# The second block's norms and turns of both merged halves, tile by tile beside the output projection

### What does this kernel compute?

```python
def second_block(x, ...):
    n = _rmsnorm(h, pre_mix_gain[l])
    proj = jnp.einsum('bsd,dc->bsc', n, w_in[l])
    ...
    a_out = _spatial_gating(a_u, a_v, ...)            # (1, 1024, 512)
    b_out = _forgetting_attention(q, k, v, f, b_f)    # (1, 1024, 512), 8 heads of 64
    merged = jnp.concatenate([_rmsnorm(a_out, out_norm_a_gain[l]),
                              _rmsnorm(b_out, out_norm_b_gain[l])], axis=-1)
    mix = jnp.einsum('bsc,cd->bsd', merged, w_out[l])
    h = h + _rmsnorm(mix, post_mix_gain[l])
    n2 = _rmsnorm(h, pre_ffn_gain[l])
    ...                                               # gated MLP, norm, residual
```

### Which lines change?

`turn_b`, `turn_a` and the three barriers around them are gone. ScalarE takes the squares of the gated half during attention (one tile after every fourth of the first 32 items) and those of the attention half in its last 16 items, the last tile's behind it. GpSimd takes each tile's root by an addition and a power, instead of VectorE's 15 short operations for all tiles; the last four weight tiles of the projection are split behind the roots. Scaling (VectorE), turning (TensorE), high part (ScalarE) and low part (VectorE) go tile by tile, both halves together. TensorE turns tile i + 1 ahead of projection step i of the first column half, and waits there for tile i's low parts. ScalarE and VectorE empty the steps of that half between their tiles' work. `o2` is stored by column instead of by row tile, so that the high part `mbh` can overwrite it; `xs_m` lies over the values of attention. The gain rows are loaded before attention, and SyncE's loads for the MLP start once the last tile is scaled.

```diff
@@ -1623,7 +1623,7 @@
                 nc.scalar.activation(self.ex[:, n % 3, m, 0:w], src, ACT.Exp, bias=negmax[:, n % 3, m:m + 1],
                                      accum_out=psum_l[:, n % 3, m:m + 1]).then_inc(self.s[f"exp{m}"], 1)
 
-        def act(self, act):
+        def act(self, act, beside=None):
             self.act_exp(act, 0)
             self.act_exp(act, 1)
             if self.maps == 2:
@@ -1634,6 +1634,8 @@
                         self.evacuate(act, nc.scalar.copy, b)
                 if n + 2 < len(self.items):
                     self.act_exp(act, n + 2)
+                if beside:
+                    beside(act, n)
 
         def dve_max(self, v, n, link):
             w = self.ncols(self.items[n][1])
@@ -1673,8 +1675,12 @@
                 v.wait_ge(self.s["exp0"], n + 1)
                 link(v.reciprocal(rl[:, n % 3, 0:1], psum_l[:, n % 3, 0:1]))
             v.wait_ge(self.s["pv"], self.first[n + 1])
-            v.tensor_scalar(self.out[:, i, h * self.dv:(h + 1) * self.dv], self.obank(n), rl[:, n % 3, 0:1],
-                            None, ALU.mult).then_inc(self.s["o_out"], 1)
+            if self.maps == 2:
+                dst = self.out[:, i, h * self.dv:(h + 1) * self.dv]
+            else:
+                c = i * P + (h % 2) * self.dv
+                dst = self.out[:, h // 2, c:c + self.dv]
+            v.tensor_scalar(dst, self.obank(n), rl[:, n % 3, 0:1], None, ALU.mult).then_inc(self.s["o_out"], 1)
 
         def dve(self, v, link):
             N = len(self.items)
@@ -2171,22 +2177,95 @@
     bfc = at("bfc", [NH2, 2], F32, 3136)
     onecol = at("onecol", [P, 1], F32, 3168)
     negc = at("negc", [P, NH2, SEQ], F32, O_X)
-    o2 = at("o2", [P, NT, HALF], F32, O_X + 32768)
+    o2 = at("o2", [P, 4, SEQ], F32, O_X + 32768)
     ex2 = at("ex2", [P, 3, 1, SEQ], F32, O_X + 49152)
     at2 = at("at2", [P, 3, 4, P], F32, O_H + 73728)
     att2 = Attention("att2", q2, k2, v2, o2, NH2, ST, 0, 1, ex2, at2, bias=negc)
-    mbh = at("mbh", [P, 4, SEQ], F32R, O_X)
-    mbl = at("mbl", [P, 4, SEQ], F32R, O_X + 16384)
-    mah = at("mah", [P, 4, SEQ], F32R, O_X + 32768)
-    mal = at("mal", [P, 4, SEQ], F32R, O_X + 49152)
+    mah = at("mah", [P, 4, SEQ], F32R, O_X)
+    mal = at("mal", [P, 4, SEQ], F32R, O_X + 16384)
+    mbh = at("mbh", [P, 4, SEQ], F32R, O_X + 32768)
+    mbl = at("mbl", [P, 4, SEQ], F32R, O_X + 49152)
     gb_m = at("gb_m", [P, D], F32, O_H + 32768)
     junk_m = at("junk_m", [P, HALF], F32, O_H + 36864)
-    xs_m = at("xs_m", [P, 2, D], F32, O_H)
+    xs_m = at("xs_m", [P, 2, 2, HALF], F32, O_H + 40960)
     gains_a, gains_b = io["out_norm_a_gain_2"][0], io["out_norm_b_gain_2"][0]
-    turn_b = Turn("turn_m", NT, lambda i: o2[:, i, :], 1, HALF, gb_m[:, HALF:D], xs_m,
-                  lambda b, lo: (mbl if lo else mbh)[:, b:b + 4, :], lambda i: i * P)
-    turn_a = Turn("turn_m", NT, lambda i: au[:, i, :], 1, HALF, gb_m[:, 0:HALF], xs_m,
-                  lambda b, lo: (mal if lo else mah)[:, b:b + 4, :], lambda i: i * P, turn=1)
+    m_sq, m_rooted = sem("turn_m_sq"), t1_rooted
+    m_scaled, m_turned, m_hi, m_lo = (sem("turn_m_" + n) for n in ("scaled", "turned", "hi", "lo"))
+    M_BANKS = [(1, 2), (4, 5), (6, 7)]
+
+    def act_m_square(act, i, part):
+
+        n = i if part else NT + i
+        if n:
+            act.wait_ge(m_sq, n)
+        if not part:
+            act.wait_ge(att2.s["o_out"], len(att2.items) - 2 * NT + 2 * i + 2)
+        src = au[:, i, :] if part else o2[:, :, i * P:(i + 1) * P]
+        junk = junk_m[:, :] if part else junk_m[:, :].rearrange("p (k c) -> p k c", k=4)
+        nc.scalar.activation(junk, src, ACT.Square, accum_out=stat[:, i, part:part + 1]).then_inc(m_sq, 1)
+
+    def act_beside_att2(act, n):
+
+        if n < 4 * NT and n % 4 == 3:
+            act_m_square(act, n // 4, 1)
+        last = n - (len(att2.items) - 2 * NT)
+        if last >= 3 and last % 2 == 1:
+            act_m_square(act, (last - 3) // 2, 0)
+
+    def pool_m_root(pool, i, part):
+        n = i if part else NT + i
+        pool.wait_ge(m_sq, n + 1)
+        nc.gpsimd.tensor_scalar(tmpa[:, i, part:part + 1], stat[:, i, part:part + 1], 1.0 / HALF, EPS,
+                                ALU.mult, ALU.add).then_inc(root_eps, 1)
+        eps_added[0] += 1
+        pool.wait_ge(root_eps, eps_added[0])
+        nc.gpsimd.tensor_tensor(rst[:, i, part:part + 1], tmpa[:, i, part:part + 1], mhalf[:, 0:1], ALU.pow)\
+            .then_inc(m_rooted, 1)
+
+    def dve_m_scale(v, i):
+        for part in range(2):
+            v.wait_ge(m_rooted, N1 + (i if part else NT + i) + 1)
+            if i >= 2:
+                v.wait_ge(m_turned, 2 * (i - 2) + part + 1)
+            if part:
+                dst, src, gain = xs_m[:, i % 2, 1, :], au[:, i, :], gb_m[:, 0:HALF]
+            else:
+                dst, gain = (t.rearrange("p (k c) -> p k c", k=4) for t in (xs_m[:, i % 2, 0, :], gb_m[:, HALF:D]))
+                src = o2[:, :, i * P:(i + 1) * P]
+            v.scalar_tensor_tensor(dst, src, rst[:, i, part:part + 1], gain, ALU.mult, ALU.mult).then_inc(m_scaled, 1)
+
+    def pe_m_turn(pe, i):
+        for part in range(2):
+            pe.wait_ge(m_scaled, 2 * i + part + 1)
+            for k in range(4):
+                t = pe.transpose(ps[:, M_BANKS[i % 3][part], k * P:(k + 1) * P],
+                                 xs_m[:, i % 2, part, k * P:(k + 1) * P], ident[:, :])
+            t.then_inc(m_turned, 1)
+
+    def pe_m_ahead(pe, i):
+
+        if i == 0:
+            pe_m_turn(pe, 0)
+        if i + 1 < NT:
+            pe_m_turn(pe, i + 1)
+        pe.wait_ge(m_lo, 2 * (i + 1))
+
+    def m_views(i, part):
+        c = slice(i * P, (i + 1) * P)
+        hi, lo = (mah, mal) if part else (mbh, mbl)
+        return ps[:, M_BANKS[i % 3][part], :].rearrange("p (k c) -> p k c", k=4), hi[:, :, c], lo[:, :, c]
+
+    def act_m_hi(act, i):
+        for part in range(2):
+            src, hi, lo = m_views(i, part)
+            act.wait_ge(m_turned, 2 * i + part + 1)
+            nc.scalar.copy(hi, src).then_inc(m_hi, 1)
+
+    def dve_m_lo(v, i):
+        for part in range(2):
+            src, hi, lo = m_views(i, part)
+            v.wait_ge(m_hi, 2 * i + part + 1)
+            v.tensor_tensor(lo, src, hi.bitcast(F32), ALU.subtract).then_inc(m_lo, 1)
 
 
     GLU0 = STEP_V + N1
@@ -2198,7 +2277,7 @@
         + [("a", U_V2, i) for i in range(NT)]
     OUT2_0 = PLAN2_0 + len(plan2)
 
-    def pe_out(pe, base, units, xa, xb, apart, turns):
+    def pe_out(pe, base, units, xa, xb, apart, turns, ahead=None):
 
         for h in range(2):
             for i in range(NT):
@@ -2221,6 +2300,8 @@
                     if last:
                         pe.drain().then_inc(w_free, 1)
                     return mm
+                if h == 0 and ahead:
+                    ahead(pe, i)
                 pe_step(pe, n, work)
                 if h == 1 and i >= 3:
                     if i < NT - 1:
@@ -2330,7 +2411,7 @@
 
 
     K = {n: i + 1 for i, n in enumerate((
-        "ssm", "att1", "turn_o", "glu", "split_y", "qkv2", "att2", "turn_b", "turn_a"))}
+        "ssm", "att1", "turn_o", "glu", "split_y", "qkv2"))}
 
     def col(ap):
         return ap.rearrange("(m p) -> p m", p=P)
@@ -2413,7 +2494,7 @@
         sp.wait_ge(f_c, 1)
         sp.dma_start(cd, fl_a[:, :]).then_inc(cst, 16)
         sp_weights(sp, U_Q2, len(stream))
-        sp.wait_ge(met, 3 * K["turn_a"])
+        sp.wait_ge(m_scaled, 2 * NT)
         sp_beside_out(sp, 2, mlp2)
         mlp2.sp(sp)
         mlp2.sp_last_down(sp)
@@ -2447,7 +2528,11 @@
             if i >= 2:
                 post[1].pool_root2(pool, i - 2)
         mlp1.down_over(pool)
-        pool_weights(pool, u, len(stream))
+        pool_weights(pool, u, len(stream) - 4)
+        for part in (1, 0):
+            for i in range(NT):
+                pool_m_root(pool, i, part)
+        pool_weights(pool, len(stream) - 4, len(stream))
         pool_beside_out(pool, 2, mlp2)
         mlp2.pool(pool)
         mlp2.pool_down_lo(pool, NF - 1)
@@ -2532,12 +2617,7 @@
         pe_plan(pe, plan2, PLAN2_0, (xh, xl), xk, mix)
         done()
         att2.pe(pe)
-        done()
-        turn_b.pe(pe)
-        done()
-        turn_a.pe(pe)
-        done()
-        pe_out(pe, OUT2_0, U_O2, (mah, mal), (mbh, mbl), False, post[2])
+        pe_out(pe, OUT2_0, U_O2, (mah, mal), (mbh, mbl), False, post[2], pe_m_ahead)
         mlp2.pe(pe, out_emptied(OUT2_0), lambda pe, i: None)
 
     @block.scalar
@@ -2622,18 +2702,18 @@
         act.wait_ge(cst, 16)
         for h in range(NH2):
             act.dma_start(negc[:, h, :], rowb(cd[h])).then_inc(tile_in[h], 16)
-        att2.act(act)
-        done()
         load(act, "gb_m", gb_m[:, 0:HALF], rowb(gains_a))
         load(act, "gb_m", gb_m[:, HALF:D], rowb(gains_b))
-        turn_b.act(act, junk_m)
-        done()
-        turn_a.act(act, junk_m)
-        done()
-        load_gains(2)
-        for i in range(NT):
```

(27 more changed lines are left out.)

### What did one profiled run look like?

How to read it: one execution, slowest core, us unless ns; L and a number is a source line. 1 busy time by engine, 2 the same in 40 slices (tenths; PEclk the granted TensorE clock), 3 DMA queues, 4 the chain that set the end, 5 groups by cost and what they waited for, 6 DMA issues and landing times.

```text
span 2691.2 us, 33052 instructions
## 1 busy us (share of the span) xinstructions
PE 2446.8 (91%) x11846; PEld 1984.9 (74%) x11846; DVE 1493.4 (55%) x2116; ACT 797.6 (30%) x1512; POOL 1117.1 (42%) x835
## 2 busy tenths in 40 slices
PE   8998877489799999999989998885979999999996
PEld 8976654377688888888868886774868888888885
DVE  5984656344555565555673411664256565555556
ACT  4321344513422222222232002443242222222222
POOL 3210120016355566555674442000446655565553
PEclk8998899589999999999999999996999999999999
DMA  5446400012211111111152112001121111111113
GB/s 139 132 127 175 141 32 1 4 55 75 78 47 47 58 55 50 47 47 58 47 188 61 47 55 98 1 1 47 55 86 59 47 47 51 58 55 47 47 59 141
DMA packets 177347, 179.49 MB, mean 67 GB/s; under 512 B 39752, under 2 KB 139976, under 8 KB 177248
## 3 DMA queue, kind: packets, MB, share of 16 engines
q1 hardware_dynamic: 171376, 163.96, 19.8%
q10 hardware_dynamic: 5872, 14.22, 1.6%
HBM read 147.65 MB, written 30.49 MB: 66 GB/s over the span
## 4 chain that ended last, share of the span: by engine, by line
PE 80%; DVE 7%; ACT 5%; issue 3%; DMA 2%; POOL 2%; SPq 0%; ACTq 0%; POOLq 0%; DVEq 0%
PE ps L267 22%; PE ps L268 22%; PE ps L269 22%; PE ps L1546 3%; PE ps L1576 3%; PE ps L1562 2%; ACT ex L1623 2%; DVE hbuf L513 1%; PE ps L562 1%; DMA msb<-ssm_lags 1%; DVE hbuf L2045 1%; PE ps L1551 1%; PE ps L2528 1%; PE ps L2480 1%; PE ps L436 1%
## 5 line engine op out<-in xcount | busy, mean ns | idle before, releaser
L2045 DVE TENSOR_TENSOR hbuf<-hbuf,ps 128x1024 f32<-128x1024 f32 x320 | 390.6, 1221 | 252.4 <-PE ps L269 232.0
L207 POOL TENSOR_TENSOR wgt<-raw,ones 128x512 fp32r<-128x512 f32 x76 | 86.6, 1140 | 777.5 <-PE ps L269 622.2
L267 PE MATMUL ps<-mlp_dh,mlp_fh 128*128 128x512 f32 x672 | 264.4, 393 | 12.8 <-POOL mlp_dzl L1846 10.0
L269 PE MATMUL ps<-mlp_dh,mlp_fl 128*128 128x512 f32 x672 | 263.1, 392 | 0.0
L268 PE MATMUL ps<-mlp_dl,mlp_fh 128*128 128x512 f32 x672 | 262.5, 391 | 0.0
L1833 POOL TENSOR_TENSOR mlp_s_raw<-mlp_gh_raw,mlp_s_raw 128x512 f32<-128x512 f32 x44 | 57.1, 1297 | 284.0 <-PE ps L269 284.0
L267 PEld LDWEIGHTS ps<-mlp_dh,mlp_fh 128*128 128x128 f32 x672 | 126.6, 188 | 43.7 <-POOL mlp_dzl L1846 10.8
L268 PEld LDWEIGHTS ps<-mlp_dl,mlp_fh 128*128 128x128 f32 x672 | 126.7, 189 | 27.5
L269 PEld LDWEIGHTS ps<-mlp_dh,mlp_fl 128*128 128x128 f32 x672 | 126.4, 188 | 27.7
L1846 POOL TENSOR_TENSOR mlp_dl<-mlp_d_raw,mlp_dh 128x1024 fp32r<-128x1024 f32 x42 | 113.8, 2710 | 46.5 <-ACT mlp_dh L2022 46.5
L1546 PE MATMUL ps<-k,q 64*128 64x512 f32 (+6 forms) x416 | 89.6, 533 | 46.5 <-ACT ex L1623 45.2
(11 more groups left out here) (483 smaller groups left out, 6809.3 us busy)
## 6 DMA issues: line engine op xcount, KB each, us to landing
h<-hbuf SPq DMA_DIRECT2D x24, 512.0 KB, 2.9
mlp_d_raw<-in_w_down SPq DMA_DIRECT2D x21, 512.0 KB, 3.5
mlp_d_raw<-in_w_ffn_out SPq DMA_DIRECT2D x21, 512.0 KB, 3.2
raw<-in_w_in SPq DMA_DIRECT2D x40, 256.0 KB, 2.9
raw<-in_w_out SPq DMA_DIRECT2D x32, 256.0 KB, 2.6
res_b<-h SPq DMA_DIRECT2D x16, 512.0 KB, 4.1
mlp_ul<-in_w_up SPq DMA_DIRECT2D x22, 256.0 KB, 3.0
mlp_uh_raw<-in_w_up SPq DMA_DIRECT2D x22, 256.0 KB, 3.4
```

What stands on the lines that cost most here:

```text
L207: nc.gpsimd.tensor_tensor(wh[:, s, :], r, ones[:, 0:1].broadcast_to([P, 512]), ALU.mult).then_inc(w_hi, 1)
L267: pe.matmul(out, lhs[0], rhs[0], start=first, stop=False, skip_group_check=over)
L269: return pe.matmul(out, lhs[1], rhs[0], start=False, stop=last, skip_group_check=over)
L2045: v.tensor_tensor(self.acc[:, i, :], self.acc[:, i, :], src, ALU.add).then_inc(self.s["added"], 1)
```

### What were the times without the change?

| what | value |
| --- | --- |
| median of 3 runs | 2701.26 us (2700.58 to 8859.35) |
| the profiled execution | 2693.33 us, span 2691.2 us |
| PE busy | 2446.8 us (91%) |
| DVE busy | 1493.4 us (55%) |
| ACT busy | 797.6 us (30%) |
| POOL busy | 1117.1 us (42%) |
| the chain that ended last | PE 80%, DVE 7%, ACT 5%, issue 3% |
| granted clock, by fortieths of the span | mostly 0.9 or more; 0.6 in the 28th (1817 to 1884 us) |

### Faster or slower?

New time over old: 0.9844, so faster.

The changed kernel takes 2657.89 us (median of 4 runs, 2656.39 to 2658.91) against 2700.92 us of the kernel before: the ratio is 0.9844, with a 95% interval of 0.9825 to 0.9864, so 43.0 us or 1.6% less. One run of the kernel before took 8859.35 us; the ratio leaves it out, the median of four counts it. The profiled execution took 2656.39 us with a span of 2654.6 us.

The account below looks back on a forecast made before the run. The prediction took TensorE to be held up by a serial stage of 47.9 us between attention and the output projection. Its terms, 43 - 7.5 - 1 = 35 us saved, gave 2666 us, range 2655 to 2682.

Parts of the forecast that it names:

- no gain above 2%: Whole kernel: a gain over 2% needs 54 us, more than the whole gap; chance 0.02.
- Four scales and two subtractions: Ahead of the first projection step: only this VectorE work must remain, 4.3 us, so the projection starts about 43 us earlier.
- The transposes of six tiles: Between the projection's steps: transposes of tiles 2 to 7 now stand there, 1.26 us per tile, costing 7.5 us.
- The clock falls in the gap as before: Between attention and projection: the clock was expected to fall as before, so the projection's slow first 5 us stay.
- The squares fall in ScalarE's waits: In attention: squares of 0.72 us each fall in gaps where ScalarE waits for TensorE; 1 us allowed.
- What follows moves forward as a block: Behind the projection's start: all that follows moves forward together, by 35 us.
- The way to the other side: Attention and projection: delays of 2 us for each of 16 items and eight tiles give 2714 us; slower had chance 0.03.

### Why was the prediction right on the side and the range, and short on the size?

The main cause of the measured gain, 43.0 us (2700.92 to 2657.89), is that TensorE no longer stands still between attention and the output projection: the gap fell from 47.9 us, of which it was busy for 17.3, to 3.9. It comes from several parts, none of which holds most of it. The stage from attention's last write to the second column half of the projection became 41.0 us shorter in the traces (95.32 to 54.30; 40.6 with a second trace of the changed kernel, 54.76, from which the pieces are counted, each by one trace):

- Turning the tiles beside the projection instead of ahead of it is worth 13.3 us, the largest single piece that a run measured. With all eight tiles turned before the projection's first step the stage was that much longer: the gap was 20.2 us, in which VectorE was busy for 20.17, and the kernel took 2670.4 us.
- GpSimd's roots tile by tile in place of VectorE's chain: in a kernel with the squares behind attention and all tiles turned first, one chain for all roots put back made the stage 5.9 us longer. The kernel before had two, each with 5.3 us between the last square and the first high copy, 10.6 us in all by its trace.
- Squares during attention are worth 8.1 us: with all 16 behind it the gap was 12.2 us and the kernel took 2665.0 us.
- Both halves in one pass are worth 3.9 us: with the squares behind attention and all tiles turned first, the stage was that much longer when the attention half went through ahead of the gated half.
- The earlier first square, without the barrier and the gain loads ahead of it, gives 2.6 us, by the traces alone.

These add up to 38.5 of the 40.6 us; what holds the last 2 was not found, and no run took out the barriers by themselves. The first and third add up: with all tiles turned first and the squares behind attention the stage was 21.4 us longer (8.1 + 13.3), and the kernel took 2678.3 us, still 20 us under the kernel before.

The prediction said 2666 us, within 2655 to 2682, and no gain above 2%. By its steps:

- Four scales and two subtractions, 4.3 us, stay ahead of the first step, so the projection starts 43 us earlier: right. The gap was 3.90 us in both traces of the changed kernel, 44.0 us less.
- The transposes of six tiles cost 7.5 us between the steps, 1.26 us for each tile: mis-sized. Eight of them cost 0.87 us each time, 5.2 us in all. What was read was the duration of a group that had waited first; what counts is the time from product to product. The kernel before showed that too: in the second column half its eight transposes without such a wait cost 0.88 us (6.46 from step to step against 5.58).
- The clock falls in the gap as before and the projection's slow first 5 us stay: wrong. The granted clock was 1.00, the 2.4 GHz level, through the gap and the first steps in the first trace; in a second execution its mean was 0.70 in the gap and 0.91 in the first step. Without the transposes the eight steps of the column half took 45.2 us (50.40 - 5.2) against 47.43 before, so 2.2 us came back that the sum did not have (1.8 in the second execution).
- The squares fall in ScalarE's waits and cost 1 us: right in kind, 0.4 us in size. From the 8th item's write to the 62nd attention took 138.63 us with squares and 138.61 without, and from there to the last 5.13 and 4.73. Only near the end does one stand in the way, when a square delays a copy that TensorE waits for, as these lines of the changed kernel show:

```profile
1819.71 0.62 ACT L2205 ACTIVATE junk_m<-o 128x512 f32<-128x512 f32 x1
...
1820.32 0.56 ACT L1609 COPY at<-ps 128x512 f32<-128x512 f32 x1
...
1820.94 0.97 PEld L1576 LDWEIGHTS ps<-av,at 128*128 128x128 f32 x8 [0.37 <-ACT at L1609]
```

- What follows moves forward as a block: right as far as the MLP. The second column half starts with the same wait of 0.26 us for a weight tile, and the first wait of the MLP, 3.46 us, is in both traces, 40.0 us earlier. Behind it the shift is 37.2 us in these two traces (the last copy into the MLP's sums starts at 2006.1 instead of 2043.3): the granted clock in the 20 us from the MLP's second wait on was 0.67 and 0.82 where the kernel before had 0.87 and 1.00. The second trace of the change had 0.79 and 0.87 there.
- The way to the other side, 2 us lost for each of 16 items and eight tiles: it did not happen. The squares cost 0.4 us in all, and no projection step waited for a tile's low part after the first.

With the measured terms the sum is 44.0 - 5.2 + 2.2 - 0.4 = 40.6 us, against 35 predicted. All four terms were off the same way, and the measured time lies 2.9 us above the lower end of the range. The timed medians differ by 43.0 us, and by 42.3 when both kernels were timed again. The two profiled executions differ by 36.9 us only (2693.33 to 2656.39), as attention ended 0.9 us later in that of the change and its MLP took 2.8 us back. Why the medians differ by more is open: the profiled execution of the kernel before was 7.6 us under its median, and what the others lost has no trace.

The Trainium skill's page "Perfetto Trace Analysis" says under "Optimizing Scalar/DVE Operations": "If Scalar/Vector aren't saturated, but are causing bubbles on other engines, breaking up instructions may allow work to be completed sooner." This case agrees as far as it goes: GpSimd's roots for one tile at a time instead of VectorE's for all at once are worth 5.9 us of the stage, although they take GpSimd 12.5 us in all and the chain took VectorE 3.15. The engine changed along with the size of the pieces, so the size alone is not shown.

### What carries over to other kernels?

Where one engine's stage ends in a chain over all tiles (statistics, roots, scales, turns) ahead of a product that needs only one tile to start, count what the first tile needs, 3.9 us here, and hide the rest behind the product's own steps. Take the whole-set operations apart as well: one chain of roots over all tiles costs not only its 3.15 us but the first scale and the first turn behind it. Put the statistics into the waits of the stage before, and look at its last items, where they can still delay the end.

### What did the runs show of the hardware?

- The clock at the projection's start did not go by the length of the gap. With the squares behind attention the gap was 12.2 us: TensorE stood idle for 8.56 us, the mean granted clock of the gap was 0.60, then 16 transposes ran for 3.67 us, and only the first product was slow (0.72 us); the first step had 0.96. With all tiles turned first the gap was 20.2 us: TensorE was never idle for more than 1.7 us, but worked in groups of transposes with waits between them, at a mean of 0.64, and the first 6.1 us of the projection ran at 0.51, close to the 1.2 GHz level. With both of these at once the gap was 28.9 us, and the first 6.7 us of the projection had 0.68. The changed kernel itself had 1.00 through its gap in one execution and 0.70 in another. Each is one trace, and what decides it is not shown.
- Transposes alone brought the clock back in one trace: with all tiles turned first TensorE ran nothing else from attention's end on, at 0.50 from 2.3 us behind it, and the granted clock stood at 1.00 again for 3.4 us (from 15.9 us behind attention's end) before it fell in the wait for the last low part.
- GpSimd's power on 128 x 1 took 0.55 us beside attention and 0.94 us beside VectorE's scales, its addition 0.19 and 0.47 us. Both are off the path here. In the six traces with these roots each of the powers that took 0.91 to 0.94 us began while a scale ran, and the others took 0.55 us.

```profile
1824.09 0.55 POOL L2222 TENSOR_TENSOR rst<-tmpa,mhalf 128x1 f32<-128x1 f32 x1
...
1825.56 0.47 POOL L2218 TENSOR_SCALAR tmpa<-stat 128x1 f32<-128x1 f32 x1 [0.92 <-ACT junk_m L2205]
...
1826.12 0.94 POOL L2222 TENSOR_TENSOR rst<-tmpa,mhalf 128x1 f32<-128x1 f32 x1
```

The Trainium skill's page "SBUF — State Buffer" says under "SBUF: two separate sides" that VectorE and GpSimd share one pair of ports under an exclusive lock, which a VectorE instruction with two SBUF inputs contends for with a GpSimd instruction that reads SBUF. The trace agrees with this: the scales read the values and the gains from SBUF, and beside them the power took 0.94 us instead of 0.55.
